# Two convolution units per token block at the opening of a state-space mixer, with the step-size weights in buffers of their own

### Which function is being tuned?

```python
def rmsnorm(x, g):
    xf = x.astype(F32)
    xf = xf * lax.rsqrt(jnp.mean(xf * xf, axis=-1, keepdims=True) + EPS)
    return (xf * g.astype(F32)).astype(x.dtype)

def mixer_ssd(h, conv_hist, ssm_state, w_in, conv_w, conv_b, dt_bias, a_log, d_skip, norm_g, w_out):
    p = h @ w_in
    z = p[..., :SSM_INNER]
    xbc = p[..., SSM_INNER:SSM_INNER + SSM_CONV_CH]
    dt_raw = p[..., SSM_INNER + SSM_CONV_CH:]
    xbc, new_conv = causal_dwconv(xbc, conv_hist, conv_w)
    xbc = jax.nn.silu(xbc + conv_b)
    ...
    dt = jax.nn.softplus(dt_raw.astype(F32) + dt_bias.astype(F32))
    a = -jnp.exp(a_log.astype(F32))
    ...

# layer 1
hp = rmsnorm(xp, g[0])
mp, nccp, nssp = mixer_ssd(hp, zero_conv, zero_state, *wts)
xp = xp + rmsnorm(mp, g[1])
```

### What does the change do?

Within each token block, `tensor` now runs convolution unit 0, convolution unit 1 (`project_second`, into three other banks) and then the step sizes. The step-size weights leave the ring of weight units: they get buffers, a load and a split of their own. The norm factors are summed with tokens on the partitions (12 matmuls with one column instead of 4 with 384), so that root and reciprocal work on 3 columns, and a new `spread` matmul brings the inverses back to 384 columns; the end of the feed-forward does the same for block 0, and copies the result. In the first group the elementwise work on the step sizes comes after the splits of the first two convolution units, and the SiLU of unit 0 and the sums of the step sizes move from unit 1 to unit 2. The diff, cut to its core:

```diff
@@ -762,14 +764,29 @@
         n = self.squares.index(b)
-        for i in range(KD // 2):
-            pe.wait_ge(self.pair_ready, KD // 2 * n + i + 1)
-            pe.matmul(self.x_banks[b][:, 0:BW], self.c.ones, self.slot(b, 2 * i), start=(i == 0),
-                      stop=(i == KD // 2 - 1)).then_inc(self.pair_used, 1)
+        for k in range(BT):
+            for i in range(KD // 2):
+                if k == 0:
+                    pe.wait_ge(self.pair_ready, KD // 2 * n + i + 1)
+                mm = pe.matmul(self.x_banks[b][:, BW + k:BW + k + 1], self.slot(b, 2 * i)[:, k * P:(k + 1) * P],
+                               self.c.ones[:, 0:1], start=(i == 0), stop=(i == KD // 2 - 1))
+                if k == BT - 1:
+                    mm.then_inc(self.pair_used, 1)
+    def spread(self, pe, b):
+        n = self.squares.index(b)
+        pe.wait_ge(self.factor_ready, n + 1)
+        for k in range(BT):
+            mm = pe.matmul(self.x_banks[b][:, k * P:(k + 1) * P], self.inv_x[:, n, k:k + 1].to_broadcast([P, P]),
+                           self.c.ident, start=True, stop=True)
+        mm.then_inc(self.spread_ready, 1)
     def tile_ready(self, pe, b):
         def wait(k):
+            if b == 1 and k == 6:
+                self.spread(pe, 2)
             if k < self.pool_lo:
@@ -778,16 +795,16 @@
-    def tensor(self, pe, first, second):
-        if self.res:
-            self.rms_y.sums(pe, self.res[0])
-        if 0 in self.squares:
-            self.sums(pe, 0)
+    def tensor(self, pe, first, second, third):
+        self.rms_y.sums(pe, self.res[0])
         for b in range(BLOCKS):
             first(b, self.tile_ready(pe, b))
             if b == 0:
                 self.sums(pe, 1)
             second(b)
+            if b == 0:
+                self.spread(pe, 1)
+            third(b)
             if b == 0:
@@ -802,36 +819,27 @@
         act.wait_ge(self.pair_used, KD // 2 * (self.squares.index(b) + 1))
-        c.nc.scalar.activation(c.acc[:, blk(b)], self.x_banks[b][:, 0:BW], AF.Sqrt, bias=c.eps[:, 0:1],
-                               scale=MODEL_SCALE).then_inc(self.root_ready, 1)
+        c.nc.scalar.activation(self.root_x[:, self.squares.index(b), :], self.x_banks[b][:, BW:BW + BT], AF.Sqrt,
+                               bias=c.eps[:, 0:1], scale=MODEL_SCALE).then_inc(self.root_ready, 1)
     def high(self, act, b):
         for j in range(KD):
             act.wait_ge(self.h_ready, KD * b + j + 1)
             self.c.nc.scalar.copy(self.c.x_hi[:, j, blk(b)], self.h[:, j]).then_inc(self.hi_ready, 1)
-    def scalar(self, act, between=None):
-        if self.res:
-            self.rms_y.roots(act, self.res[0])
-        if 0 in self.squares:
-            self.square(act, 0, range(KD))
-            between(0)
-            self.square(act, 1, range(0, 4))
-            self.root(act, 0)
-            self.high(act, 0)
-            between(1)
-            self.square(act, 1, range(4, KD))
-        else:
-            self.high(act, 0)
-            self.square(act, 1, range(KD))
-        self.square(act, 2, range(0, 6))
+    def scalar(self, act, between):
+        self.rms_y.roots(act, self.res[0])
+        self.high(act, 0)
+        between()
+        self.square(act, 1, range(KD))
+        self.square(act, 2, range(0, 2))
         self.root(act, 1)
-        self.square(act, 2, range(6, KD))
+        self.square(act, 2, range(2, KD))
         self.high(act, 1)
         self.root(act, 2)
         self.high(act, 2)
-    def residual(self, dve):
+    def residual(self, dve, midway):
         v, c, b = self.c.nc.vector, self.c, self.res[0]
@@ -849,49 +857,49 @@
                 add_x(j - 1)
+            if j == 5:
+                midway()
         add_x(KD - 1)
     def factor(self, dve, b):
-        acc, n = self.c.acc[:, blk(b)], self.squares.index(b)
+        n = self.squares.index(b)
         dve.wait_ge(self.root_ready, n + 1)
-        self.c.nc.vector.reciprocal(acc, acc).then_inc(self.factor_ready, 1)
-        dve.wait_ge(self.factor_ready, n + 1)
+        self.c.nc.vector.reciprocal(self.inv_x[:, n, :], self.root_x[:, n, :]).then_inc(self.factor_ready, 1)
     def normed(self, dve, b, tiles):
         c = self.c
+        if b:
+            dve.wait_ge(self.spread_ready, b)
+        factor = self.x_banks[b][:, 0:BW] if b else c.acc[:, blk(b)]
         for j in tiles:
             if b:
                 if j < self.pool_lo:
                     dve.wait_ge(self.lo_pool, self.pool_lo * (b - 1) + j + 1)
                 else:
                     dve.wait_ge(self.lo_dve, (KD - self.pool_lo) * (b - 1) + j - self.pool_lo + 1)
-            c.nc.vector.scalar_tensor_tensor(self.h[:, j], c.y[:, j, blk(b)], c.gain(*self.pre, j), c.acc[:, blk(b)],
+            c.nc.vector.scalar_tensor_tensor(self.h[:, j], c.y[:, j, blk(b)], c.gain(*self.pre, j), factor,
                                              ALU.mult, ALU.mult).then_inc(self.h_ready, 1)
-    def low(self, dve, b):
+    def low(self, dve, b, midway=None):
         c = self.c
         for j in range(self.pool_lo, KD):
+            if midway and j == 4:
+                midway()
             dve.wait_ge(self.hi_ready, KD * b + j + 1)
             c.nc.vector.tensor_tensor(c.x_lo[:, j, blk(b)], self.h[:, j], c.x_hi[:, j, blk(b)], ALU.subtract
                                       ).then_inc(self.lo_dve, 1)
-    def vector(self, dve, between=None):
-        if 0 in self.squares:
-            between(0)
-            self.factor(dve, 0)
+    def vector(self, dve, between):
         self.normed(dve, 0, range(0, 4))
-        if self.res:
-            self.rms_y.inverses(dve, self.res[0])
+        self.rms_y.inverses(dve, self.res[0])
         self.normed(dve, 0, range(4, KD))
         self.low(dve, 0)
-        if self.res:
-            self.residual(dve)
-        else:
-            between(1)
-        for b in (1, 2):
-            self.factor(dve, b)
-            self.normed(dve, b, range(KD))
-            self.low(dve, b)
+        between()
+        self.residual(dve, lambda: self.factor(dve, 1))
+        self.normed(dve, 1, range(KD))
+        self.low(dve, 1, lambda: self.factor(dve, 2))
+        self.normed(dve, 2, range(KD))
+        self.low(dve, 2)
@@ -2150,10 +2160,17 @@
                 pe.wait_ge(dn_add, 16 * n_dn)
-                for k in range(KD // 2):
-                    pe.wait_ge(pair_ready, k + 1)
-                    pe.matmul(bank[5][:, 0:BW], c.ones, x_sq[:, 2 * k], start=(k == 0), stop=(k == KD // 2 - 1)
-                              ).then_inc(pair_used, 1)
+                pe.wait_ge(pair_ready, KD // 2)
+                for k in range(BT):
+                    for i in range(KD // 2):
+                        mm = pe.matmul(bank[5][:, BW + k:BW + k + 1], x_sq[:, 2 * i, k * P:(k + 1) * P], c.ones[:, 0:1],
+                                       start=(i == 0), stop=(i == KD // 2 - 1))
+                mm.then_inc(pair_used, 1)
+                pe.wait_ge(x_inv_ready, 1)
+                for k in range(BT):
+                    mm = pe.matmul(bank[5][:, k * P:(k + 1) * P], x_root[:, 1, k:k + 1].to_broadcast([P, P]), c.ident,
+                                   start=True, stop=True)
+                mm.then_inc(x_spread, 1)
@@ -2331,9 +2348,11 @@
             if squares:
-                act.wait_ge(pair_used, KD // 2)
-                a.activation(c.acc[:, blk(0)], bank[5][:, 0:BW], AF.Sqrt, bias=c.eps[:, 0:1], scale=MODEL_SCALE
+                act.wait_ge(pair_used, 1)
+                a.activation(x_root[:, 0, :], bank[5][:, BW:BW + BT], AF.Sqrt, bias=c.eps[:, 0:1], scale=MODEL_SCALE
                              ).then_inc(root_ready, 1)
+                act.wait_ge(x_spread, 1)
+                a.copy(c.acc[:, blk(0)], bank[5][:, 0:BW])
@@ -2610,10 +2629,10 @@
                 tail.residual(dve, b - 1, range(4, KD))
-            c.split_lo(dve, end + 1, 0)
             if squares:
                 dve.wait_ge(root_ready, 1)
-                v.reciprocal(c.acc[:, blk(0)], c.acc[:, blk(0)])
+                v.reciprocal(x_root[:, 1, :], x_root[:, 0, :]).then_inc(x_inv_ready, 1)
+            c.split_lo(dve, end + 1, 0)
@@ -2745,10 +2766,21 @@
+    def high(self, act):
+        act.wait_ge(self.w_loaded, 16)
+        self.c.nc.scalar.activation(self.w_hi, self.w_raw, AF.Copy, scale=WSCALE).then_inc(self.w_hi_ready, 1)
+    def low(self, dve):
+        dve.wait_ge(self.w_hi_ready, 1)
+        self.c.nc.vector.scalar_tensor_tensor(self.w_lo, self.w_raw, WSCALE, self.w_hi, ALU.mult, ALU.subtract
+                                              ).then_inc(self.w_lo_ready, 1)
     def project(self, pe, b):
-        s, c = self.s, self.c
-        wh = c.w_hi[:, s % 2, 0:KD * SHEADS].rearrange("p (k h) -> p k h", k=KD)
-        wl = c.w_lo[:, s % 2, 0:KD * SHEADS].rearrange("p (k h) -> p k h", k=KD)
+        c = self.c
+        wh, wl = (x.rearrange("p (k h) -> p k h", k=KD) for x in (self.w_hi, self.w_lo))
+        if b == 0:
```

(100 more changed lines are left out.)

### What did one profiled run look like?

How to read it: one execution, slowest core, us unless ns; L and a number is a source line. 1 busy time by engine, 2 the same in 40 slices (tenths; PEclk the granted TensorE clock), 3 DMA queues, 4 the chain that set the end, 5 groups by cost and what they waited for, 6 DMA issues and landing times. The chain is left out here.

```text
span 2973.7 us, 49541 instructions
## 1 busy us (share of the span) xinstructions
PE 2815.5 (95%) x19018; PEld 1898.5 (64%) x19018; DVE 2086.5 (70%) x3330; ACT 1147.9 (39%) x2141; POOL 875.2 (29%) x715
## 2 busy tenths in 40 slices
PE   7999999899999999689999999999888999999996
PEld 4666655677777776455555565565454777777774
DVE  6554348777777766879559559659677777777766
ACT  4333235433424333435325325325344424334332
POOL 2022114322303212247217217316324313313121
PEclk9999999999999999889999999999989999999998
DMA  3200232111111113220220220120141111111123
GB/s 129 54 29 22 44 109 91 35 52 58 40 61 43 47 54 103 99 73 1 86 69 7 73 66 23 63 73 26 62 134 44 49 53 58 38 63 44 61 70 112
DMA packets 82664, 179.66 MB, mean 60 GB/s; under 512 B 15616, under 2 KB 44032, under 8 KB 82304
## 3 DMA queue, kind: packets, MB, share of 16 engines
q1 hardware_dynamic: 82432, 176.50, 18.1%
HBM read 147.53 MB, written 28.94 MB: 59 GB/s over the span
## 5 line engine op out<-in xcount | busy, mean ns | idle before, releaser
L2630 POOL TENSOR_TENSOR f_mids<-f_eo,f_mids 128x576 f16<-128x576 f32 (+1 forms) x108 | 170.4, 1585 | 584.3 <-ACT f_mids L2170 318.9
L2039 PE MATMUL f<-f_t_parts,f_s_hi 128*128 128x288 f16 x912 | 261.2, 286 | 0.0
L2040 PE MATMUL f<-f_t_parts,f_s_lo 128*128 128x288 f16 x912 | 261.2, 286 | 0.0
L2037 PE MATMUL f<-f_t_parts,f_s_hi 128*128 128x288 f16 x912 | 261.2, 286 | 0.0
L2697 POOL TENSOR_TENSOR f_work<-f_work,acc 128x576 f32<-128x576 f32 x76 | 118.4, 1577 | 281.8 <-ACT f_work L2311 281.8
L2037 PE MATMUL f<-x_hi,w_hi 128*128 128x288 f16 x608 | 176.5, 290 | 15.9 <-issue 15.9
L2503 DVE SCALAR_TENSOR_TENSOR y<-f,y 128x288 f32<-128x288 f32 x320 | 133.9, 453 | 67.8 <-PE f L2040 67.1
L2039 PE MATMUL f<-x_lo,w_hi 128*128 128x288 f16 x608 | 176.6, 290 | 0.0
L2040 PE MATMUL f<-x_hi,w_lo 128*128 128x288 f16 x608 | 176.3, 290 | 0.0
L2037 PE MATMUL f<-f_mids,f_s_hi 128*128 128x288 f16 x576 | 164.9, 286 | 2.1 <-DVE y L2503 1.4
L2039 PE MATMUL f<-f_mids,f_s_hi 128*128 128x288 f16 x576 | 164.9, 286 | 0.0
(11 more groups left out here) (446 smaller groups left out, 8562.2 us busy)
## 6 DMA issues: line engine op xcount, KB each, us to landing
w_raw<-in_gate_up SPq DMA_DIRECT2D x88, 512.0 KB, 3.8
w_raw<-in_ssm_w SPq DMA_DIRECT2D x56, 512.0 KB, 3.7
w_raw<-in_down SPq DMA_DIRECT2D x48, 384.0 KB, 3.3
mid_x<-y SPq DMA_DIRECT2D x18, 768.0 KB, 4.6
w_raw<-in_ab_w_in SPq DMA_DIRECT2D x18, 512.0 KB, 3.6
ss_state<-in_state SPq DMA_DIRECT2D x32, 256.0 KB, 3.5
out_new_state<-ss_state SPq DMA_DIRECT2D x32, 256.0 KB, 2.1
f_t_parts<-mid_x SPq DMA_DIRECT2D x8, 768.0 KB, 5.9
```

The lines of the kernel that those rows point to most:

```text
L2037: nc.tensor.matmul(out[:, 0:PW], wh[:, cols], xh, start=(begins and k == 0), stop=False, skip_group_check=not begins)
L2039: nc.tensor.matmul(out[:, 0:PW], wh[:, cols], xl, start=False, stop=False, skip_group_check=not begins)
L2040: mm = nc.tensor.matmul(out[:, 0:PW], wl[:, cols], xh, start=False, stop=(ends and k == st.k - 1), skip_group_check=not begins)
L2630: g.tensor_tensor(part(k, n, 1, width), src, part(k, n, 0, width), ALU.subtract).then_inc(eo_lo, 1)
```

### How fast was the old version?

| what | value |
|---|---|
| time, median of 3 runs | 2973.41 us (2972.66 to 2976.91) |
| the profiled execution's own time | 2975.53 us |
| its span | 2973.7 us |
| TensorE busy | 2815.5 us (95%) |
| VectorE busy | 2086.5 us (70%) |
| ScalarE busy | 1147.9 us (39%) |
| GpSimd busy | 875.2 us (29%) |
| mean granted TensorE clock | 0.974 |

### What was expected?

TensorE was taken as the limit, starved where the change acts by waits ending on VectorE. The sum, -10.4 - 1 + 3 + 3 with 2 to 4 us back from clock, gave about -8 us: 2965 us, range 2958 to 2972.

### What happened to the run time?

The edit hardly moved the run time (+0.23%).

The changed kernel takes 2980.3 us in the median (2976.49 to 2986.71), the kernel before 2973.38 us on the same chips: a ratio of 1.0023, 95% interval 1.0017 to 1.0029. It is slower by about 7 us, where 2965 us was forecast. The profiled execution took 2980.76 us, with a span of 2979.0 us and a mean granted clock of 0.973.

What follows compares the result with a forecast made beforehand.

Steps and rivals of the forecast that it cites:

- The waits that were to vanish, 10.4 us: TensorE's waits for `x_lo` of blocks 1 and 2 (7.8 us) and before unit 1 (2.6 us), nearly all filled by unit 1.
- `x_lo` about 4 us sooner: On VectorE, the reciprocals for blocks 1 and 2 leave the stream, so `x_lo` comes about 4 us sooner.
- The boundary between the stages: A spread and a copy replace the 2.55 us reciprocal, the larger weight split costs about 0.8 us; 1 us gained.
- 3 us of new work on TensorE: Twelve one-column sums take about 3 us against some 2 us for four wide ones; with the spreads, 3 us lost.
- The new wait of 4 us, "partly covered": Unit 3 waits for unit 0's buffer, freed by VectorE's convolution after the step-size arithmetic: 4 us, counted as 3.
- 2 to 4 us back from TensorE's clock: TensorE's clock falls after waits like those removed, so 2 to 4 us come back.
- The strongest way to the other side: VectorE's convolutions limit the first group, every later unit waits for a pad buffer: 2980 us; chance of slower 0.08.

### Why was the prediction wrong?

The changed kernel was forecast at 2965 us and took 2980.3 us, 7 us more than the kernel before. The main cause is two losses of about equal size, each shown by a run that takes it away alone. One lies in the opening of the mixer, where what the change gained is given back in waits for pads, the buffers that a unit's result is copied into and that VectorE's convolution gives back: mending two orders there (unit 2's copy ahead of unit 0's SiLU on ScalarE, the end of the step sizes' arithmetic one unit earlier on VectorE) brought 2973.1 us. The other lies outside the diff's code: the change makes TensorE's program longer, and the hardware loop over the middle groups came to lie where its jump back costs more; 60 small matmuls of no use ahead of the loop brought 2973.9 us, with the opening unchanged. With both taken away the kernel took 2967.1 us, close to the forecast.

**The waits that were to vanish, 10.4 us: right in size, only in part for the reason given.** TensorE waited 7.8 us for the low halves `x_lo` of blocks 1 and 2 and 2.6 us before unit 1; the changed kernel has none of these waits beyond 0.4 us. The forecast had unit 1's work fill them. With unit 1 put back behind all blocks, though, only 2.1 us came back. The 2.6 us had ended on a weight split whose ring buffer the step-size weights held, and went with the buffers of their own; without unit 1 part of the 7.8 was filled by the new sums themselves.

**`x_lo` about 4 us sooner: wrong.** The reciprocals fell from 2.54 to 0.17 us, but VectorE now waits 2.25 and 2.09 us for the spreads on TensorE, and in the changed kernel `x_lo` of blocks 1 and 2 comes within 0.3 us of when it came before. With unit 1 put back it came 2.2 and 0.8 us sooner.

**The boundary between the stages: 1 us gained was too much.** The reciprocal fell from 2.55 to 0.17 us, but behind it come a spread of 1.65 us and a copy of 0.48 us, and ahead of it a weight split that is longer by 0.8 us. VectorE starts on the mixer 15.41 us after the feed-forward's last spread in both kernels: nothing gained.

**3 us of new work on TensorE: about right.** The one-column sums for blocks 1 and 2 cover 7.1 us and their spreads 1.6, the wide sums before 6.2.

**The new wait of 4 us, "partly covered": the step that failed in the opening.** The sum had 3 us for it. It is two waits, 4.68 and 4.00 us, and nothing covers them. The forecast saw that the convolution of unit 0 now comes after the step sizes' arithmetic. It did not follow ScalarE's order, in which a table load and a SiLU, 2.5 us, stand between that convolution and the copy that TensorE waits for. Nor did it ask what the shifted VectorE stream would run into: GpSimd's memset of 7.78 us, beside which two multiplications took 7.20 us instead of 0.94. The same clash stands in the kernel before, where the two took 6.78 us, but TensorE had no wait behind them:

```profile
1273.72 7.78 POOL L3647 MEMSET y<- 128x9216 f32 x1
1275.46 6.78 DVE L3393 TENSOR_SCALAR ss_xbc<-ss_pad,ss_taps 128x1024 f32<-128x1024 f32 x2
```

In the changed kernel the end of the step sizes' arithmetic stood behind them, with ScalarE waiting for it and the next unit's copy queued after. Moving the memset by one unit took the 4.00 us away.

The Trainium skill, in "SBUF — State Buffer", section "Who interferes with whom", says that VectorE and GpSimd share a port pair as an exclusive lock, which a `tensor_scalar` in a two-port mode has to wait for, and that an operation with two SBUF inputs contends only with a GpSimd instruction that reads SBUF. The runs agree: the multiplication lasted until about the memset's end (7.01 us, and 5.45 us when the memset was moved, against 0.75 alone), and the SCALAR_TENSOR_TENSOR beside it took its usual 1.22 us. Whether this TENSOR_SCALAR runs in such a mode no run shows.

**2 to 4 us back from TensorE's clock: wrong sign over the opening.** Where the old waits had been it did come back: from 1220 to 1262 us the mean granted clock was 0.96, where it had been 0.84. But after each wait for a pad the clock fell to half (0.51 and 0.58 on average over the next 4.5 and 4.1 us), and from 1262 to 1300 us it was 0.87, where it had been 1.00; over the whole opening it was 0.84, and 0.87 before. That fits that mending the orders gave 8.8 us in the opening and not only the 6.3 us of wait.

**The strongest way to the other side named the right place and the right time, for half the reason.** It said 2980 us if VectorE's convolutions became the limit and every later unit waited for a pad. Two of the four later units waited, and that cost about 9 us of an expected gain; the step from there to 2980 came from the loop. That the number fits is luck.

**What the sum had no term for: the place of the loop.** In the changed kernel TensorE waits 3.91 us behind the jump back, where it waited 1.56 us, and runs at a mean clock of 0.61 for the next 4.1 us; the round takes 234.4 us instead of 230.3. The kernel before with nothing but 66 small matmuls added took 2979.8 us, against 2973.6 without them, and its round 235.1 us; its second wait falls between two matmuls that follow each other without a wait in the code. Putting unit 1 back where it was left the round long (234.8 us). So it is neither the new order nor any buffer. Between kernels that differ mainly in this, the time differs by about 6 us: 6.4, 6.1 and 6.3 us in the three pairs of medians. The traces show 3.6, 5.3 and 4.7 us of that in the round with the jump; they are of single executions, and where the rest lies was not found.

What TensorE waits for there is most likely its own program. The traces also time transfers of 16 KB on a queue that the DMA view calls "instruction": 154 in each run, one for every 256 or 257 TensorE instructions in the median, so they are taken to be TensorE's code. This row of the changed kernel's DMA view, from 1678.9 to 1682.9 us, has the one in question (transfers, MB, share):

```profile
q8 instruction: 1, 0.02, 1.7%
```

It runs from 1680.18 to 1681.25 us, between the last matmul ahead of the jump (ended 1678.98) and the first behind it (1682.89). In all eight kernels the first matmul behind the jump starts 1.6 to 2.0 us after the end of such a transfer. Where the wait was short, that transfer had begun before the jump (in the kernel before 1675.98 to 1676.91, the last matmul ended at 1677.14). In the three kernels with one long wait it began 1.2 to 2.2 us after the last matmul had ended; in the two with a split wait the second matmul starts 1.3 and 1.4 us after the end of a further one. The order in time is shown in eight traces; that the transfer is what TensorE waits for is inferred from it, and what decides which part of the loop is held at the jump stays open.

The Trainium skill, in "Runtime: NRT & Kernel Launch", section "Instruction fetch mechanics", says that a taken branch whose target isn't held has to fetch its page before execution goes on. The traces agree with it, by the times just given.

### What carries over to other kernels?

When a change fills one engine's waits, follow each other engine's program order behind it to the next buffer that is handed back, and ask what long instruction of a neighbour the shifted stream will now run beside. Where a hardware loop lies behind the change, compare the time of a round before and after: a longer program ahead of the loop alone moved this kernel by about 6 us. Before a change is judged, add some instructions of no use ahead of the loop to both kernels; a difference of 0.2% can be the loop's place and not the change.

### What did the runs show of the hardware that was not expected?

- TensorE's wait behind the jump back of a hardware loop was 1.5 to 1.9 us in three kernels and 3.9 to 5.2 us in the others, in two of them split around a single matmul (1.52 and 2.90 us in one). Adding 60 or 66 small matmuls ahead of the loop switched it, in either direction.
- VectorE's TENSOR_SCALAR of 128x1024 float32, 0.75 us alone, took 5.45 to 7.01 us beside a GpSimd memset of 7.78 us, and ended about when the memset did.
- All eight traces show a 16 KB transfer on an instruction queue that ends 1.6 to 2.0 us before TensorE's first matmul behind the jump; in the kernels with a long wait the last such transfer begins only after the jump.
